# Latent attention: logits of two heads at a time with the rotary parts in the two halves of the array, and the softmax weights turned one step later

## The chip, the cores and the metric

One NeuronCore of one Trainium2 chip runs one program. The metric is device time in microseconds (us) of one launch; lower is better. The engines are named as in the profile: PE is TensorE (its weight loads stand apart as PEld), DVE is VectorE, ACT is ScalarE, POOL is GpSimd, SP issues most DMAs. Engines run their own instruction streams and wait for each other on semaphores.

## What is computed

The kernel computes two blocks of two layers each on one sequence of 256 tokens with 16 meta tokens ahead of it (T = 272 columns). The change touches the second block's latent attention alone: eight heads, each with a part of 128 channels without rotation ("nope") and a rotary part of 64 channels, whose key is shared by all heads.

```python
def mla_mixer(hn, w_q_a, q_a_norm_g, w_q_b, w_o, k, v, cos, sin, chunk_id, valid_key):
    cq = rmsnorm_2(hn @ w_q_a, q_a_norm_g)
    q = (cq @ w_q_b).reshape(B, L, MLA_HEADS, MLA_NOPE + MLA_ROPE)
    q = jnp.concatenate([q[..., :MLA_NOPE], apply_rope(q[..., MLA_NOPE:], cos, sin)], axis=-1)
    q = q * ((MLA_NOPE + MLA_ROPE) ** -0.5)
    for qb in range(L // Q_BLOCK):
        s, e = qb * Q_BLOCK, (qb + 1) * Q_BLOCK
        sc = jnp.einsum('bqhd,bkhd->bhqk', q[:, s:e], k[:, :e]).astype(jnp.float32)
        sc = jnp.where(mask[None, None], sc, MASK_VALUE)
        p = jax.nn.softmax(sc, axis=-1).astype(v.dtype)
        outs.append(jnp.einsum('bhqk,bkhd->bqhd', p, v[:, :e]))
    return jnp.concatenate(outs, axis=1).reshape(B, L, MLA_HEADS * MLA_V) @ w_o
```

## The kernel before

Everything is written by hand: each engine has its own function, the order of its instructions is the order of the code, and every dependence is a semaphore wait. Large products go by "units" of weights: SP loads a slab, ACT copies it to a rounded form (`hi`, L1204), DVE makes the rest (`lo`, L1800), and PE multiplies (L601, L603, L605 in `chunk`; L664 to L666 in `rows`). ACT and DVE run ahead of PE by up to five and four units, then wait for PE.

PSUM has eight banks in two rings of four. The class `Banks` hands them out in turns: the n-th `take` of a ring waits on PE until the bank of the (n-4)-th take has been emptied. The ring `lin` serves the unit products, the ring `aux` (`small` in the code of PE) the small steps of attention.

Latent attention runs as a loop over steps t = 0 to 12, written separately for PE, ACT and DVE; POOL has a loop over heads. On PE a step holds, in this order:

- a unit product: for t < 8 the queries of head t (`chunk(("mn", t))`, 18 matmuls), after that a slice of the output projection (`rows`, 24 matmuls, head t-8). Step 2 has the units of the rotary queries of heads 4 to 7 (`("mr", 1, 0)`, `("mr", 1, 1)`) ahead of it, with the logits of head 0 between them.
- `attended`, head t-4: weights times values (L932), into a bank that ACT and DVE empty (`y_hi`, L1499; `y_lo`, L2130).
- `weights_turned`, head t-3: four transposes of the softmax weights, into two banks: L915 and L917 into the first, which ACT empties (L1494), L919 and L921 into the second, which DVE empties (`rest_turned`, L2121, L2124).
- `mla_logits`, head t-1: for each of two blocks of queries (144 and 272 keys) one matmul of the nope part (L1095) and one of the rotary part (L1096). All are fp32, and each shows as two MATMUL records. The rotary matmul also spans all 128 rows: the rotary queries of two heads lie one above the other in `m_qr`, and the key tile `m_km[:, head % 2]` has zeros in the other head's half.

The logits of a head then pass through `mla_highest` on DVE (mask and largest, L2492, L2495, L2498), the exponentials on ACT (L1721, two with a sum each), the reciprocal on DVE (L2503), the division on POOL (L2583, L2584), and only then the turning on PE. The bank of the logits is free when the second exponential has ended. ACT copies the queries of a head to SBUF at the end of its step (L1733).

The order on ACT in step t is: `hi` of one unit, the turned weights of head t-4, `y_hi` of head t-5, the exponentials of head t-2, the copy of the queries of head t. On DVE: `lo`, reciprocal of head t-3, rest of the turned weights of head t-4, `y_lo` of head t-5, `mla_highest` of head t-2. Since PE makes the logits of head t-1 in step t, ACT and DVE handle in their step t what PE made in its step t-1.

The first block's sparse attention has a step that is built as the change builds this one: `index_heads` (L877) makes the products of two heads in turns, one with its 64 channels in the lower rows, one in the upper.

Of the kernel before, what the change touches and what calls it, by code (L numbers as in the profile page):

```python
# [13 lines left out]
P = 128  # L14
# [8 lines left out]
NKEY = (144, 272)  # L23
# [100 lines left out]
def build(nc, A, out):  # L124
    ctx = ExitStack()
    with ctx:
# [137 lines left out]
        m_qr = ar(4, TQ)  # L264
# [299 lines left out]
        def _(e):  # L564
# [79 lines left out]
            def rows(stage, x, ks):  # L644

                nonlocal n_mm
                u = len(unit_end)

                parts = [ks[:-1], ks[-1:]] if len(ks) > 1 else [ks]
                for j, part in [(2 * b + c, part) for b in range(KC // 2) for part in parts for c in range(2)]:
                    if ks[0] == 0 and j % 2 == 0:
                        lin.take(w, (stage, "sum", j // 2), stage + "o", 2)
                    ps = lin.bank((stage, "sum", j // 2))[:, (j % 2) * TQ:(j % 2) * TQ + TQ]
                    for k in part:
                        q = k - ks[0]
                        hi, lo = unit_hi(u + q), unit_lo(u + q)
                        w.wait_ge(s_hi, u + q + 1)
                        w.wait_ge(s_lo, u + q + 1)  # L660
                        w.wait_ge(x.s_hi, k + 1)
                        w.wait_ge(x.s_lo, k + 1)
                        ps_, own, rest = (in_turns(v) for v in (ps, x.hi[:, k, NM:T], x.lo[:, k, NM:T]))
                        e.matmul(ps_, hi[:, j, :], own, start=(k == 0 and j % 2 == 0), stop=False)  # L664
                        e.matmul(ps_, hi[:, j, :], rest, start=False, stop=False)  # L665
                        i = e.matmul(ps_, lo[:, j, :], own, start=False,  # L666
                                     stop=(k == KC - 1 and j % 2 == 1))
                    if part[-1] == ks[-1] and (j == KC - 1 or (ks[-1] == KC - 1 and j % 2 == 1)):
                        i.then_inc(s_mm, 1)
                        n_mm += 1  # L670
                        lin.filled[(stage, "sum", j // 2)] = n_mm
                unit_end.extend([n_mm] * len(ks))

            def small(key, by, steps=1):
                return aux.take(w, key, by, steps)

            def done(i, key):
                nonlocal n_ax
                i.then_inc(s_ax, 1)
                n_ax += 1  # L680
                aux.filled[key] = n_ax
# [228 lines left out]
            def weights_turned(stage, hd, E, pe, s_p):  # L910

                E0, E1 = (E[:, KEYS[b]] for b in range(2))
                ps = small((stage + "P", hd, 0), "A")
                w.wait_ge(s_p, 3 * hd + 1)
                e.transpose(ps[:, 0:P], E0[:, 0:P], ident)  # L915
                w.wait_ge(s_p, 3 * hd + 2)
                done(e.transpose(ps[:, P:2 * P], E1[:, 0:P], ident), (stage + "P", hd, 0))  # L917
                ps = small((stage + "P", hd, 1), "D")
                e.transpose(ps[:, P:2 * P], E1[:, P:2 * P], ident)  # L919
                w.wait_ge(s_p, 3 * hd + 3)  # L920
                done(e.transpose(ps[0:2 * NM, 0:P], pe.rearrange("p a n -> p (a n)"), ident), (stage + "P", hd, 1))  # L921

            def attended(stage, hd, vt, pt):
                key = (stage + "V", hd)
                ps = small(key, stage)
                for b in range(2):
                    w.wait_ge(*aux.emptied((stage + "P", hd, b)))
                w.wait_ge(*aux.emptied((stage + "v", hd)))
                w.wait_ge(*aux.emptied(stage + "late"))
                to = (ps[:, 0:TQ], ps[:, P:TQ], ps[:, 0:TQ].rearrange("p (a n) -> p a n", a=2)[:, :, 64:P])  # L930
                for g in range(3):
                    i = e.matmul(to[g], vt[:, g, hd * P:(hd + 1) * P], pt[:, QOFF[g]:QOFF[g + 1]],  # L932
                                 start=(g == 0), stop=(g == 2))
                done(i, key)
# [148 lines left out]
                keys_in_rows(("mv", c), tmp[4 + c % 2], *lin.emptied(("mv", c)))  # L1083

            def mla_logits(hd):
                w.wait_ge(*lin.emptied(("mn", hd)))
                w.wait_ge(*lin.emptied(("mK", hd)))
                w.wait_ge(s_qr, hd // 4 + 1)
                w.wait_ge(s_qs, 4 * (hd // 4) + 4)
                w.wait_ge(s_km, 4)  # L1090
                ps = small(("mL", hd), "A")
                for b in range(2):
                    n = NKEY[b]
                    blk = slice(b * P, (b + 1) * P)
                    e.matmul(ps[:, KEYS[b]], m_q[hd % 3][:, blk], m_KT[:, hd, 0:n], start=True, stop=False)  # L1095
                    i = e.matmul(ps[:, KEYS[b]], m_qr[:, hd // 2, blk], m_km[:, hd % 2, 0:n], start=False, stop=True)  # L1096
                done(i, ("mL", hd))

            together([("ma", 0), ("ma", 1)], x, NM, T, lambda: total(("n", 6), "A", s_ssq[6], 13, ssq[0], T))
            for c in range(4):  # L1100
# [17 lines left out]
            for t in range(13):  # L1118
                if t == 2:
                    chunk(("mr", 1, 0), "D", x_cq, NM, T)  # L1120
                    mla_logits(0)
                    chunk(("mr", 1, 1), "D", x_cq, NM, T)
                if t < 8:
                    chunk(("mn", t), "A", x_cq, NM, T)
                else:
                    rows("m", y_mla, [t - 8])
                if 0 <= t - 4 < 8:
                    attended("m", t - 4, m_vt, m_pt[(t - 4) % 2])
                if 0 <= t - 3 < 8:
                    weights_turned("m", t - 3, m_E[(t - 3) % 4], m_pe[(t - 3) % 4], s_mp)  # L1130
                if 1 <= t - 1 < 8:
                    mla_logits(t - 1)
            rows("m", y_mla, [5, 6, 7])


# [52 lines left out]
        def _(e):  # L1188
# [307 lines left out]
            def y_hi(stage, hd, signal):  # L1496
                key = (stage + "V", hd)
                w.wait_ge(*aux.full(key))
                e.activation(ah[:, hd, NM:T], aux.bank(key)[:, 0:TQ], ACT.Copy).then_inc(signal, 1)  # L1499
# [203 lines left out]
            hi()  # L1703
            hi()
            mla_v(7)
            for t in range(13):
                hi()
                if t < 2:
                    late_in_rows("m", m_vt, range(4 * t, 4 * t + 4))
                if 0 <= t - 4 < 8:  # L1710
                    weights_turned("m", t - 4, m_pt[(t - 4) % 2])
                if 0 <= t - 5 < 8:
                    y_hi("m", t - 5, s_myh)
                hd = t - 2
                if 0 <= hd < 8:
                    key = ("mL", hd)
                    w.wait_ge(s_mmax, 5 * hd + 5)
                    if hd >= 4:
                        w.wait_ge(*aux.full(("mP", hd - 4, 1)))
                    for b in range(2):  # L1720
                        i = e.activation(m_E[hd % 4][:, KEYS[b]], aux.bank(key)[:, KEYS[b]], ACT.Exp,  # L1721
                                         bias=m_stat[:, 1, 2 * hd + b:2 * hd + b + 1], scale=192.0 ** -0.5,
                                         accum_out=m_stat[:, 2, 2 * hd + b:2 * hd + b + 1])
                    i.then_inc(aux.empties(key, "A"), 1)
                if t == 2:
                    hi()
                    hi()
                if t < 8:
                    key = ("mn", t)
                    w.wait_ge(*lin.full(key))  # L1730
                    if t >= 3:
                        w.wait_ge(*aux.full(("mL", t - 3)))
                    e.activation(m_q[t % 3], lin.bank(key)[:, 0:TQ], ACT.Copy).then_inc(lin.empties(key, "A"), 1)  # L1733
# [35 lines left out]
        def _(e):  # L1769
# [735 lines left out]
            lo()  # L2505
            lo()
            q_rope(0)
            for t in range(13):

                if t == 3:  # L2510
                    mla_highest(1)
                lo()
                if t == 2:
                    mla_highest(0)
                    lo()
                    mla_inverse(0)
                    q_rope(1)
                if t == 3:
                    mla_inverse(1)
                    lo()  # L2520
                if 2 <= t - 3 < 8:
                    mla_inverse(t - 3)
                if 0 <= t - 4 < 8:
                    rest_turned("m", t - 4, m_pt[(t - 4) % 2])
                if 0 <= t - 5 < 8:
                    y_lo("m", t - 5, s_myh)
                if 2 <= t - 2 < 8:
                    mla_highest(t - 2)
            rows_h("m", s_mout, 7, lambda k: G(gcol["norm_ffn_g_2"] + 8 + k))


# [370 lines left out]
```

## Time and profile before

| | |
|---|---|
| median of 3 runs | 1350.17 us (1350.08 to 1350.35) |
| profiled execution | 1350.41 us |
| span of its trace, first to last instruction | 1348.6 us |
| outside the span | 1.8 us |
| PE busy | 1341.5 us, 99% of the span |
| DVE, ACT, POOL busy | 75%, 53%, 22% |
| PE in the chain that ended last | 99% |
| latent attention, steps 0 to 12 | about 1092 to 1147 us on the trace |

A row of a timeline has the start, the length, engine, line, operation, tiles, shapes and how many instructions were merged into it, then in brackets the idle time before and who ended it. The length of a PE row is modelled and includes the way through the array, so that lengths overlap: what a matmul costs in a stream is the distance from its start to the next start.

### The profile page before, as it was taken

What the parts mean: (1) busy time and instruction counts of PE and PEld (TensorE: products, weight loads), DVE (VectorE), ACT (ScalarE), POOL (GpSimd) and SP (SyncE); (2) the same over time, 40 slices, a digit from 0 to 9 for tenths busy, and PEclk for the clock granted to TensorE, in tenths of its full rate; (3) what the DMA queues carried; (4) which work ended last, traced back from release to release, by engine and by line L of the source; (5) the groups of instructions that cost most, each with busy time, mean ns of one, the idle gap of its engine ahead of it and who ended that gap; (6) DMA issues with size and microseconds to landing.
All of it is one profiled execution on the core that took longest, in us unless ns stands there. A gap on an engine that the chain in (4) does not pass through costs nothing.

```text
span 1348.6 us, 24729 instructions
## 1 busy us (share of the span) xinstructions
PE 1341.5 (99%) x9873; PEld 1281.3 (95%) x9873; DVE 1009.2 (75%) x1613; ACT 708.1 (53%) x1167; POOL 296.7 (22%) x313
## 2 busy tenths in 40 slices
PE   9999999999999999999999999999999999999998
PEld 9999999999999888899999999999999999988886
DVE  6788766655997988888877876766557885898843
ACT  7565544444756555544444664544445565655543
POOL 1136000023152000132366744000022533120000
PEclk9999999999999999999999999999999999999999
DMA  8334665665443655555443455555554653566552
GB/s 280 126 125 157 193 188 186 194 187 161 135 159 128 218 190 191 170 200 187 160 139 126 154 187 160 187 168 177 172 172 145 191 157 127 168 202 192 193 183 77
DMA packets 220457, 229.72 MB, mean 170 GB/s; under 512 B 13664, under 2 KB 207704, under 8 KB 220344
## 3 DMA queue, kind: packets, MB, share of 16 engines
q1 hardware_dynamic: 219232, 226.24, 52.7%
q10 hardware_dynamic: 1112, 1.90, 0.6%
q8 instruction: 80, 1.31, 0.4%
q14 instruction: 33, 0.27, 0.1%
HBM read 226.80 MB, written 1.33 MB: 169 GB/s over the span
## 4 chain that ended last, share of the span: by engine, by line
PE 99%; DMA 0%; issue 0%; DVE 0%; ACT 0%; ACTq 0%; DVEq 0%
PE ps L605 28%; PE ps L603 21%; PE ps L601 20%; PE ps L598 14%; PE ps L1163 2%; PE ps L1162 2%; PE ps L1164 2%; PE ps L664 1%; PE ps L666 1%; PE ps L665 1%; PE ps L932 1%; PE ps L802 1%; PE ps L1007 1%; PE ps L790 0%; PE ps L1095 0%; PE ps L889 0%
## 5 line engine op out<-in xcount | busy, mean ns | idle before, releaser
L1204 ACT ACTIVATE uh<-raw 128x1024 fp32r<-128x1024 f32 (+4 forms) x452 | 446.7, 999 | 433.5 <-PE ps L605 372.9
L1800 DVE TENSOR_TENSOR ul<-raw,uh 128x1024 fp32r<-128x1024 f32 (+3 forms) x448 | 528.3, 1187 | 130.0 <-PE ps L605 82.1
L605 PE MATMUL ps<-xx,ul 128*128 128x272 f32 (+1 forms) x2136 | 603.1, 282 | 0.0
L601 PE MATMUL ps<-xx,uh 128*128 128x272 f32 (+1 forms) x1448 | 419.1, 289 | 0.0
L603 PE MATMUL ps<-xx,uh 128*128 128x272 f32 (+1 forms) x1448 | 414.9, 287 | 0.0
L605 PEld LDWEIGHTS ps<-xx,ul 128*128 128x128 f32 x2136 | 402.3, 188 | 0.0
L601 PEld LDWEIGHTS ps<-xx,uh 128*128 128x128 f32 x1448 | 272.4, 188 | 3.0 <-issue 1.7
L603 PEld LDWEIGHTS ps<-xx,uh 128*128 128x128 f32 x1448 | 272.6, 188 | 0.8
L605 PE MATMUL ps<-aa,ul 128*128 128x272 f32 (+1 forms) x920 | 260.7, 283 | 0.0
L598 PE MATMUL ps<-xx,uh 128*128 128x512 f32 x704 | 244.7, 393 | 0.0
L601 PE MATMUL ps<-aa,uh 128*128 128x272 f32 (+1 forms) x788 | 226.7, 288 | 0.0
L603 PE MATMUL ps<-aa,uh 128*128 128x272 f32 (+1 forms) x788 | 225.4, 286 | 0.0
L605 PEld LDWEIGHTS ps<-aa,ul 128*128 128x128 f32 x920 | 173.3, 188 | 0.0
L598 PEld LDWEIGHTS ps<-xx,uh 128*128 128x128 f32 x704 | 132.0, 187 | 30.4
L601 PEld LDWEIGHTS ps<-aa,uh 128*128 128x128 f32 x788 | 148.2, 188 | 1.0 <-issue 0.7
L603 PEld LDWEIGHTS ps<-aa,uh 128*128 128x128 f32 x788 | 148.4, 188 | 0.2
L1812 DVE TENSOR_TENSOR tmp<-ps,rbc 128x272 f32<-128x272 f32 x112 | 49.0, 439 | 79.6 <-PE ps L605 79.2
L2605 POOL TENSOR_TENSOR ssq<-h 128x272 f32<-128x272 f32 (+1 forms) x5 | 7.5, 1496 | 425.8 <-DVE h L1841 293.3
L1891 DVE TENSOR_REDUCE tmp<-ps 128x256 f32<-128x512 f32 x88 | 60.6, 689 | 19.1 <-PE ps L605 16.9
L2605 POOL TENSOR_TENSOR sqt<-h 128x272 f32<-128x272 f32 (+1 forms) x25 | 39.3, 1571 | 83.6 <-DVE h L1841 61.0
L1308 ACT ACTIVATE aa<-tmp 128x272 fp32r<-128x272 f32 (+1 forms) x88 | 37.3, 424 | 26.0 <-DVE tmp L1911 24.4
L1222 ACT ACTIVATE xx<-h,gains 128x272 fp32r<-128x272 f32 (+1 forms) x48 | 23.9, 515 | 44.8 <-DVE h L1841 40.8
(343 smaller groups left out, 1645.6 us busy)
## 6 DMA issues: line engine op xcount, KB each, us to landing
raw<-in_ffn_w SPq DMA_DIRECT2D x62, 1024.0 KB, 5.3
raw<-in_ffn_w_in SPq DMA_DIRECT2D x44, 1024.0 KB, 5.2
raw<-in_ret_w_in SPq DMA_DIRECT2D x24, 1024.0 KB, 5.1
raw<-in_ffn_w_out SPq DMA_DIRECT2D x16, 1024.0 KB, 5.7
raw<-in_gla_w_in SPq DMA_DIRECT2D x11, 1024.0 KB, 5.1
raw<-in_ret_w_o SPq DMA_DIRECT2D x8, 1024.0 KB, 5.2
raw<-in_dsa_w_in SPq DMA_DIRECT2D x7, 1024.0 KB, 5.5
raw<-in_ffn_w_out SPq DMA_DIRECT2D x8, 768.0 KB, 5.0
```

Source lines behind the costliest of these rows:

```text
L598: e.matmul(ps.rearrange("p (a n) -> p a n", a=2), hi[:, k, :], x.pair[:, :, k0 + j, n0:n1], start=first and j == 0, stop=False)
L601: e.matmul(in_turns(ps[:, 0:n1 - n0]), hi[:, k, :], in_turns(x.hi[:, k0 + j, n0:n1]), start=first and j == 0, stop=False)
L603: e.matmul(in_turns(ps[:, 0:n1 - n0]), hi[:, k, :], in_turns(x.lo[:, k0 + j, n0:n1]), start=False, stop=False)
L605: i = e.matmul(in_turns(ps[:, 0:n1 - n0]), lo[:, k, :], in_turns(x.hi[:, k0 + j, n0:n1]), start=False, stop=last and j == len(ks) - 1)
L1162: e.matmul(to, y.hi[:, k, tokens], own, start=False, stop=False)
L1163: e.matmul(to, y.hi[:, k, tokens], rest, start=False, stop=False)
L1204: i = e.activation(unit_hi(u)[:, :, cols], a, ACT.Copy)
L1308: e.activation(ffn_rows(f)[:, 0, c, n0:T], tmp[2 * c % 6][:, 0:n], ACT.Copy).then_inc(s_fh, 1)
L1800: i = e.tensor_tensor(unit_lo(u)[:, :, cols], a, unit_hi(u)[:, :, cols].bitcast(F32), ALU.subtract)
L1812: e.tensor_tensor(dst, lin.bank(key)[:, 0:T - n0], rbc[:, n0:T], ALU.mult).then_inc(lin.empties(key, "D"), 1)
L1891: e.tensor_reduce(t, lin.bank(key).rearrange("p (a n) -> p n a", a=2), AX, ALU.add).then_inc(lin.empties(key, "D"), 1)
L2605: e.tensor_tensor(sq if k else total, src, src, ALU.mult).then_inc(s_ssq[i], 1)
```

## The change

PE makes the logits of heads in pairs: 0 and 1 in step 2, 2 and 3 in step 4, 4 and 5 in step 6, 6 and 7 in step 8, right behind the unit product and ahead of `attended` and `weights_turned`. A pair takes two banks of the ring at once. First come the four nope matmuls, then the rotary ones, which now have 64 rows each and alternate between the lower and the upper half. `weights_turned` and `attended` move one step later on every engine; POOL is unchanged. Loops on ACT and DVE get a fourteenth step, without a unit.

```diff
             def mla_logits(hd):
-                w.wait_ge(*lin.emptied(("mn", hd)))
-                w.wait_ge(*lin.emptied(("mK", hd)))
+                heads = (hd, hd + 1)
...
-                ps = small(("mL", hd), "A")
+                banks = [small(("mL", a), "A") for a in heads]
+                for a, ps in zip(heads, banks):
+                    w.wait_ge(*lin.emptied(("mn", a)))
+                    w.wait_ge(*lin.emptied(("mK", a)))
+                    for b in range(2):
+                        e.matmul(ps[:, KEYS[b]], m_q[a % 3][:, b * P:(b + 1) * P], m_KT[:, a, 0:NKEY[b]], start=b == 0,
+                                 stop=False)
                 for b in range(2):
-                    n = NKEY[b]
-                    blk = slice(b * P, (b + 1) * P)
-                    e.matmul(ps[:, KEYS[b]], m_q[hd % 3][:, blk], m_KT[:, hd, 0:n], start=True, stop=False)
-                    i = e.matmul(ps[:, KEYS[b]], m_qr[:, hd // 2, blk], m_km[:, hd % 2, 0:n], start=False, stop=True)
-                done(i, ("mL", hd))
+                    for m, (a, ps) in enumerate(zip(heads, banks)):
+                        half = slice(64 * m, 64 * m + 64)
+                        i = e.matmul(ps[:, KEYS[b]], m_qr[half, a // 2, b * P:(b + 1) * P], m_km[half, m, 0:NKEY[b]],
+                                     start=False, stop=b == 1)
+                        if b:
+                            done(i, ("mL", a))
...
+                if t in (4, 6, 8):
+                    mla_logits(t - 2)
+                if 0 <= t - 5 < 8:
+                    attended("m", t - 5, m_vt, m_pt[(t - 5) % 2])
                 if 0 <= t - 4 < 8:
-                    attended("m", t - 4, m_vt, m_pt[(t - 4) % 2])
-                if 0 <= t - 3 < 8:
-                    weights_turned("m", t - 3, m_E[(t - 3) % 4], m_pe[(t - 3) % 4], s_mp)
-                if 1 <= t - 1 < 8:
-                    mla_logits(t - 1)
+                    weights_turned("m", t - 4, m_E[(t - 4) % 4], m_pe[(t - 4) % 4], s_mp)
...
-            for t in range(13):
-                hi()
+            for t in range(14):
+                if t < 13:
+                    hi()
...
-                if 0 <= t - 4 < 8:
-                    weights_turned("m", t - 4, m_pt[(t - 4) % 2])
                 if 0 <= t - 5 < 8:
-                    y_hi("m", t - 5, s_myh)
-                hd = t - 2
-                if 0 <= hd < 8:
+                    weights_turned("m", t - 5, m_pt[(t - 5) % 2])
+                if 0 <= t - 6 < 8:
+                    y_hi("m", t - 6, s_myh)
+                for hd in ((t - 2,) if t in (2, 3) else (t - 2, t - 1) if t in (4, 6, 8) else ()):
...
-                if 2 <= t - 2 < 8:
+                if t in (4, 6, 8):
                     mla_highest(t - 2)
+                    mla_highest(t - 1)
```

Two places show what moves. The first is PE in step 6. Here ps4 to ps7 are the banks of the ring `aux`. Before, the logits of head 4 (step 5) stand behind the turning of head 2:

```order
L915 MATMUL ps5<-cst,arena 128x128 [waits s_mp]
L917 MATMUL ps5<-cst,arena 128x128 [waits s_mp]
L919 MATMUL ps6<-cst,arena 128x128
L921 MATMUL ps6<-cst,arena 32x128 [waits s_mp]
L1095 MATMUL ps7<-arena 128x144 [waits s_qs,s_aux_act,s_qr,s_lin_act]
L1096 MATMUL ps7<-arena 128x144
L1095 MATMUL ps7<-arena 128x272
L1096 MATMUL ps7<-arena 128x272
```

Now the rotary parts of heads 4 and 5 (L1100, banks ps4 and ps5) are followed by `attended` of head 1 and the turning of head 2, whose second half goes into ps4:

```order
L1100 MATMUL ps4<-arena 128x144
L1100 MATMUL ps5<-arena 128x144
L1100 MATMUL ps4<-arena 128x272
L1100 MATMUL ps5<-arena 128x272
L932 MATMUL ps6<-arena 128x256 [waits s_aux_dve,s_aux_act]
L932 MATMUL ps6<-arena 128x128
L932 MATMUL ps6<-arena 128x2x64
L915 MATMUL ps7<-cst,arena 128x128 [waits s_mp]
L917 MATMUL ps7<-cst,arena 128x128 [waits s_mp]
L919 MATMUL ps4<-cst,arena 128x128 [waits s_aux_act]
L921 MATMUL ps4<-cst,arena 32x128 [waits s_mp]
```

The turning of head 2 moved behind the logits of two heads, and its L919 takes a bank that ACT has to empty first.

The second place is ACT from step 4 to the turned weights of step 5. Before (L1733 copies queries, L1204 is `hi`, L1494 empties turned weights, L1721 is an exponential), from the end of step 3:

```order
L1733 ACTIVATE arena<-ps 128x256 [waits s_ax,s_mm]
L1204 ACTIVATE uh<-raw 128x1024 [waits s_raw1]
L1494 ACTIVATE arena<-ps 128x256 [waits s_ax]
L1721 ACTIVATE arena<-ps,arena 128x144 [waits s_mmax]
L1721 ACTIVATE arena<-ps,arena 128x272
L1733 ACTIVATE arena<-ps 128x256 [waits s_mm]
L1204 ACTIVATE uh<-raw 128x1024
L1494 ACTIVATE arena<-ps 128x256 [waits s_ax]
```

Now (the same lines are six further down):

```order
L1739 ACTIVATE arena<-ps 128x256 [waits s_ax,s_mm]
L1210 ACTIVATE uh<-raw 128x1024 [waits s_raw1]
L1727 ACTIVATE arena<-ps,arena 128x144 [waits s_mmax]
L1727 ACTIVATE arena<-ps,arena 128x272
L1727 ACTIVATE arena<-ps,arena 128x144 [waits s_mmax]
L1727 ACTIVATE arena<-ps,arena 128x272
L1739 ACTIVATE arena<-ps 128x256 [waits s_ax,s_mm]
L1210 ACTIVATE uh<-raw 128x1024
L1500 ACTIVATE arena<-ps 128x256 [waits s_ax]
```

The first turned weights (head 0) stood ahead of the exponentials of head 2; they now stand behind those of heads 2 and 3, the copy of the queries of head 4 and a `hi`.

## Rows read from the trace of the kernel before

**Rows 1.** The page: span and busy times.
```profile
span 1348.6 us, 24729 instructions
PE 1341.5 (99%) x9873; PEld 1281.3 (95%) x9873; DVE 1009.2 (75%) x1613; ACT 708.1 (53%) x1167; POOL 296.7 (22%) x313
```
**Rows 2.** Waits of PE: engine, line, who is waited for; us, times, longest.
```profile
PE ps L732 <- DVE small L1940: 1.0, 1, 1.0
```
**Rows 3.** Timeline of PE: logits of head 0, then a unit product.
```profile
1098.38 0.41 PE L1095 MATMUL ps<-arena 128*128 128x144 f32 x2
1098.62 0.41 PE L1096 MATMUL ps<-arena 128*128 128x144 f32 x2
...
1099.33 0.62 PE L1096 MATMUL ps<-arena 128*128 128x272 f32 x2
...
1099.90 0.28 PE L603 MATMUL ps<-aa,uh 128*128 128x256 f32 x1
```
**Rows 4.** Timeline of PE: products of two index heads, 64 rows each.
```profile
350.87 0.28 PE L605 MATMUL ps<-xx,ul 128*128 128x256 f32 x1
351.07 0.97 PE L877 MATMUL ps<-arena 64*128 64x144 f32 x8
351.98 0.39 PE L601 MATMUL ps<-aa,uh 128*128 128x272 f32 x1
...
352.33 0.28 PE L605 MATMUL ps<-aa,ul 128*128 128x272 f32 x1
```
**Rows 5.** Timeline of PE: step 4, from attended to the logits of head 3.
```profile
1111.44 1.04 PE L932 MATMUL ps<-arena 128*128 128x256 f32 x6
1112.31 0.27 PE L915 MATMUL ps<-cst,arena 128*128 128x128 f32 x1
...
1112.64 0.27 PE L921 MATMUL ps<-cst,arena 128*32 128x128 f32 x1
1112.98 0.48 PE L1095 MATMUL ps<-arena 128*128 128x144 f32 x2
1113.30 0.41 PE L1096 MATMUL ps<-arena 128*128 128x144 f32 x2
```
**Rows 6.** Timeline of PE: last logits of step 6, attended of step 7.
```profile
1123.67 0.62 PE L1096 MATMUL ps<-arena 128*128 128x272 f32 x2
...
1124.24 0.28 PE L603 MATMUL ps<-aa,uh 128*128 128x256 f32 x1
...
1126.23 1.04 PE L932 MATMUL ps<-arena 128*128 128x256 f32 x6
```
**Rows 7.** Timelines of DVE and of ACT: what the logits of step 6 set off.
```profile
1124.37 0.18 DVE L2492 MEMSET ps<- 64x64 f32 x2 [0.43 <-PE ps L1096]
...
1125.21 0.17 DVE L2498 TENSOR_SCALAR arena<-arena 128x2 f32<-128x2 f32 x1
...
1125.41 0.38 ACT L1721 ACTIVATE arena<-ps,arena 128x144 f32<-128x144 f32 x1 [1.93 <-DVE arena L2498]
...
1126.15 0.20 ACT L1721 ACTIVATION_READ_ACCUMULATOR arena<-ps,arena 128x1 f32 x1
```
**Rows 8.** Timeline of ACT: end of head 2's exponentials, and what follows.
```profile
1112.63 0.20 ACT L1721 ACTIVATION_READ_ACCUMULATOR arena<-ps,arena 128x1 f32 x1
...
1112.99 1.06 ACT L1204 ACTIVATE uh<-raw 128x1024 fp32r<-128x1024 f32 x1
1113.94 0.39 ACT L1494 ACTIVATE arena<-ps 128x256 f32<-128x256 f32 x1
```
**Rows 9.** Timelines of ACT and of DVE: queries of head 3, last units of step 3.
```profile
1108.41 0.38 ACT L1733 ACTIVATE arena<-ps 128x256 f32<-128x256 f32 x1
...
1108.63 1.82 DVE L1800 TENSOR_TENSOR ul<-raw,uh 128x768 fp32r<-128x768 f32 x2
```
**Rows 10.** Timelines of PE and DVE: end of the sparse attention of block one.
```profile
419.73 0.36 PE L664 MATMUL ps<-aa,uh 128*128 128x256 f32 x1
...
420.50 0.42 DVE L2130 TENSOR_TENSOR aa<-ps,aa 128x256 fp32r<-128x256 f32 x1 [2.15 <-ACT aa L1499]
```

More of the change, by code:

```diff
@@ L2507, in _ @@
             q_rope(0)
-            for t in range(13):
+            for t in range(14):
                 if t == 3:
                     mla_highest(1)
-                lo()
+                if t < 13:
+                    lo()
                 if t == 2:
@@ L2522, in _ @@
                     mla_inverse(t - 3)
-                if 0 <= t - 4 < 8:
-                    rest_turned("m", t - 4, m_pt[(t - 4) % 2])
                 if 0 <= t - 5 < 8:
-                    y_lo("m", t - 5, s_myh)
-                if 2 <= t - 2 < 8:
+                    rest_turned("m", t - 5, m_pt[(t - 5) % 2])
+                if 0 <= t - 6 < 8:
+                    y_lo("m", t - 6, s_myh)
+                if t in (4, 6, 8):
                     mla_highest(t - 2)
+                    mla_highest(t - 1)
             rows_h("m", s_mout, 7, lambda k: G(gcol["norm_ffn_g_2"] + 8 + k))
```

## The prediction

> **What bounds the kernel now.** I read the page first. PE is busy for 1341.5 of 1348.6 us [rows 1]. The list of PE's waits has three entries, 1.7 us together, the longest 1.0 us at the start of the program [rows 2], none in latent attention. So PE's stream sets the time, and whatever is added to or taken from it shows in full: nothing behind latent attention has slack in which a later PE could catch up. Then I read the timeline around the code that changes, PE's starts first, then what DVE and ACT do between the logits and the moment at which their bank and the engine are free. A start is read against the next start, since lengths overlap.
>
> **Units of cost on PE.** Logits of one head: from 1098.38 to 1099.90, less the 0.12 that the L601 in between takes, 1.40 us [rows 3]. Nope and rotary matmuls have the same shapes, so half, 0.70, is rotary. Attended: 1111.44 to 1112.31, 0.87. A transpose: 0.11 (1112.31 to 1112.64 are three), turning a head 0.44 [rows 5]. A unit product of a query: 1124.24 to 1126.23 plus its first matmul, 2.10 [rows 6].
>
> **Part 1: rotary parts with 64 rows, in turns.** The trace has the same thing with the same shapes in the sparse attention: L877, eight records for two heads [rows 4]. From the L605 at 350.87 to that at 352.33 are 1.46 us; three ordinary matmuls of 0.12 are in it, so the group costs 1.10. Two heads' rotary parts cost 1.40 now. The gain is 0.30 a pair, 4 pairs, **1.2 us**. Bounds: nothing gained (64 rows bring no more than the trace's own cost at both ends of the group) is 0; full overlap would leave 0.70 and gain 0.70 a pair, 2.8 in all. I take the row of the same shapes; its two entries lie next to products of 256 and 272 columns, as they will here.
>
> The matmul before the group is followed by its first L877 after 0.20 instead of 0.12, and the last of the group and the L601 after it also take longer than usual [rows 4]. The Trainium skill, "TensorEngine Tiling (Array Packing)", section "Key Properties", says that changing the tiling mode drains TensorE; the trace agrees, and puts the price of going in and out, with weight loads that are not hidden, at 1.10 - 0.70 = 0.4 us. The Trainium skill, "TensorE: Matmul & The Clock Gate", section "Measured speedup vs the span model", would put a group of two tiles at hardly more than one matmul's length, which makes the gain 2.8; by the drain and the row it is 1.2.
>
> **Part 2: a wait that goes.** In step 4 the logits of head 3 start at 1112.98 where 1112.75 was due, and their first two records take 0.32 where head 0's took 0.24 [rows 3, 5]: they wait for their bank, whose exponentials (head 2) end at 1112.83 [rows 8]. The pair of heads 2 and 3 takes banks that were free long before. Gain **0.3**. The same place gives the price of a restart: PE starts 0.15 after ACT's end and loses 0.07 more, 0.22 in all.
>
> **Part 3: how late the logits' banks and ACT come free.** Call T the start of PE's next instruction after a pair. The last rotary record ends, by its modelled length, 0.06 after T (351.07 + 0.97 against 351.98 [rows 4]); both heads of a pair are complete only then. DVE's memset starts 0.08 after the logits' end (1123.67 + 0.62 to 1124.37), its chain runs to 1125.38, 1.01 us; ACT starts 0.03 later and ends at 1126.35, 0.94 [rows 6, 7]. So the first head's bank is free at T + 0.06 + 0.08 + 1.01 + 0.03 + 0.94 = **T + 2.12**. The second head's chain on DVE follows at T + 1.06, ends at T + 2.07, its exponentials at **T + 3.04**. Behind them stand on ACT the copy of queries, `hi` and the turned weights, which took 1.50 from the end of the exponentials (1112.83 to 1114.33 [rows 8]): the turned weights are out at **T + 4.54**. Before, one head's exponentials stood there, of logits of the step before, and this chain was done before PE asked.
>
> Where PE meets this (the order listing shows each wait):
> - **Step 5, attended of head 0.** It needs the turned weights of head 0, which ACT empties only behind the exponentials of heads 2 and 3. PE gets there after 0.10 of exposed weight load, turning 0.44 and a unit 2.10: T + 2.64. It goes on at T + 4.54 + 0.22 = T + 4.76. Wait **2.1**.
> - **Step 6, L919 of head 2.** Its bank is that of the logits of head 4, made just before. PE arrives after 0.10 + 0.87 + 0.22: T + 1.19. It goes on at T + 2.12 + 0.22 = T + 2.34. Wait **1.15**.
> - **Step 7, attended of head 2.** Again ACT's chain, T + 4.76; PE arrives at T + 2.34 + 0.22 + 2.10 = T + 4.66. Wait **0.1**.
> - **Step 8, L919 of head 4.** As in step 6, **1.15**. In step 9 no query is copied and the slice of the projection has 24 matmuls instead of 18, 0.7 us more: no wait.
>
> Behind each waiting PE instruction stands everything that PE does afterwards; nobody waits for it meanwhile but the engines that run ahead. Sum of the waits: 2.1 + 1.15 + 0.1 + 1.15 = **4.5**.
>
> **What costs nothing, and why.** The pair of heads 2 and 3 needs the queries of head 3. PE comes to it at 1098.38 + 2.50 (pair 0) + 8.43 (four units) + 0.70 = 1110.0; ACT's copy ended at 1108.79 [rows 9] and moves 1.0 to 1.1 with the logits of head 0, which are complete that much later. With the restart that is 1109.9 to 1110.1: up to 0.1 if the cover fails. DVE has finished its two units at 1110.45 [rows 9], so with the shift and one more unit (0.9) at about 1111.5, before the pair's logits at 1111.8. The division on POOL has a step more for odd heads. The banks of `attended` are asked back one step earlier by the second logits of a pair; `y_lo` is then about 0.9 us old. At the end attended of head 7 stands right ahead of the last slices; the sparse attention has that order already: its slices start at 419.73, the values are ready at 420.92, and head 7's slice comes twelve matmuls of 0.12 on, at 421.2 [rows 10]. The units of weights are made four and more products ahead and no queue of DMAs is passed.
>
> **Sum.** -1.2 - 0.3 + 4.5 = **+3.0 us**. The profiled execution has a span of 1348.6 and took 1350.41, 1.8 outside; its span would be 1351.6. It lies 0.24 above the median of the runs, 1350.17, so the median becomes **1353.2**.
>
> **Rivals.**
> - *The rotary groups overlap in full.* Gain 2.8 instead of 1.2, the waits stay: +1.4, 1351.6. For it: the mechanism is the one meant. Against: L877 with the same shapes [rows 4]. The span model of the Trainium skill's page "TensorE: Matmul & The Clock Gate" would give this.
> - *ACT is out of the way in step 5*, because the exponentials come sooner than DVE's chain of 1.01 a head lets me think (it decides if ACT's turned weights come before T + 2.6): the first wait falls away, +0.9, 1351.1. Against: ACT's order is fixed in the program and rows 7 are steady.
> - *The waits are hidden altogether*, the other side of no change: the bank of the logits is free within T + 1.2. Then -1.2 - 0.3 = -1.5, 1348.7, and with full overlap -3.1, 1347.1, faster by over 0.2%. It would need exponentials done in half the time that rows 7 show.
> - *More waiting than counted*: `hi` and `lo` come late in steps 5 to 9, since ACT stands 2 us longer in each even step, or the queries of head 3 are late, or PE's granted clock falls after a pause of 2 us. One more wait of the size of a bank wait: +4.2 to +5.0, about 1354.8. Against: a lead of four units, some 8 us.
> - *The change does not do what it says* (the two halves run one after the other): rotary parts cost 1.4 + 0.3 a pair, +1.2 instead of -1.2: +5.4, 1355.6. L877 speaks against.
>
> **How the numbers follow.** Forecast 0.74, full overlap 0.08, ACT free 0.06, hidden 0.04, more waiting 0.06, no overlap 0.02. The forecast's own range: each of the two large kinds of wait may be off by 0.3 to 0.5 and the gain by 0.3, 1352.2 to 1354.2. The range that should hold 8 in 10 takes in full overlap and part of the added waits: 1351.4 to 1354.6. A measurement of this kernel can tell 0.2%, 2.7 us, from no change. The forecast of +3.0 lies just beyond: of its 0.74 I give 0.51 to over 2.7 and 0.23 to less. Slower: 0.51 + 0.08 = 0.59. Same: 0.23 + 0.08 + 0.06 + most of hidden = 0.39. Faster: 0.02.
>
> **What would show it.** In the timeline of PE: L1100 groups of eight records that cost 1.1 us with the matmul behind; a pause of about 2.1 us ahead of L932 in step 5, released by ACT's L1500; pauses of about 1.15 ahead of L919 in steps 6 and 8, released by ACT's L1727; no pause ahead of the logits in step 4. In the list of waits PE on ACT, 4 to 4.5 us in all. I would be wrong in the mechanism if L919 came without a pause, in the size if DVE's chain for two heads took other than 2 us, and in the gain if L1100 groups came closer to 0.7.

## The result and the profile after

The changed kernel took 1353.51 us (median of 11 runs, 1353.14 to 1353.85), the kernel before 1350.38 beside it (11 runs, 1350.08 to 1351.06): a ratio of 1.0023, 95% interval 1.0015 to 1.0031, **3.1 us slower**. Forecast were 3.0 more and 1353.2.

From the page of the kernel after: the span, and the busy times that answer to [rows 1].

```profile
span 1351.5 us, 24732 instructions
PE 1339.6 (99%) x9873; PEld 1276.3 (94%) x9873; DVE 1009.2 (75%) x1613; ACT 707.6 (52%) x1167; POOL 297.5 (22%) x313
```

The span grew by 2.9 while PE's busy time fell by 1.9 (the overlapping halves leave less of it covered). So time was not added to PE's work but to its idle time. The list of PE's waits names the places (engine and line, who is waited for: us in all, times, longest):

```profile
PE ps L932 <- ACT arena L1500: 2.0, 1, 2.0
PE ps L919 <- ACT arena L1727: 1.6, 2, 0.8
PE ps L732 <- DVE small L1946: 1.0, 1, 1.0
```

The third stands in [rows 2] too; the two above it are new, and are the ones that the prediction named: attended on the turned weights, and L919 on the exponentials. The list is short of the whole loss, since it leaves out the 0.06 to 0.08 by which the next distance grows when PE starts again behind a wait (a restart, below), small waits, and the modelled end of the matmul before. The timeline gives the rest.

**How the stage is measured in all that follows.** Small pauses elsewhere (at the start of the program, at L1021) differ between executions by up to 1 us, as much as some of the effects looked for. So I take the distance from the start of the first logits to L688, the sum for the norm behind latent attention, in the timeline of PE. Of after:

```profile
1098.22 1.57 PE L1095 MATMUL ps<-arena 128*128 128x144 f32 x8
...
1166.03 0.38 PE L688 MATMUL ps<-ssq,ones 128*128 128x256 f32 x1
```

67.82 us from row to row (worked out from unrounded starts, as all such distances below). In the kernel before it is from 1098.38 [rows 3] to 1163.20, 64.82. Behind L688 every profile has the same 185.4 us to the end: the stage's difference, **+3.00**, reaches the end in full. A stage is read from one execution of each kernel; for all nine changed kernels its difference from the kernel before lies within about 0.3 of the difference of the medians.

**The groups of 64 rows.** The first pair in the timeline of PE, after:

```profile
1099.71 0.97 PE L1100 MATMUL ps<-arena 64*128 64x144 f32 x8
1100.62 0.38 PE L601 MATMUL ps<-aa,uh 128*128 128x256 f32 x1
1100.84 0.28 PE L603 MATMUL ps<-aa,uh 128*128 128x256 f32 x1
```

From 1098.22 to the L603 at 1100.84, less one L601 of 0.12, is 2.50 for two heads. Before it was 2 x 1.40 [rows 3]. The gain is 0.30 a pair, 1.2 in all, and the first L1100 comes 0.09 late, as in [rows 4].

**The three kinds of place in which PE waits.** Timeline of PE, after: attended of head 0 (step 5), the turning in step 6, attended of head 2 (step 7), the turning in step 8; the brackets hold the idle time and who ended it.

```profile
1116.29 0.89 PE L932 MATMUL ps<-arena 128*128 128x256 f32 x4 [1.96 <-ACT arena L1500]
...
1122.19 1.14 PE L932 MATMUL ps<-arena 128*128 128x256 f32 x6
...
1123.28 0.27 PE L917 MATMUL ps<-cst,arena 128*128 128x128 f32 x1
1124.38 0.33 PE L919 MATMUL ps<-cst,arena 128*128 128x128 f32 x1 [0.82 <-ACT arena L1727]
...
1126.62 0.28 PE L605 MATMUL ps<-aa,ul 128*128 128x256 f32 x1
1126.93 0.67 PE L932 MATMUL ps<-arena 128*128 128x256 f32 x2
...
1135.72 0.33 PE L919 MATMUL ps<-cst,arena 128*128 128x128 f32 x1 [0.82 <-ACT arena L1727]
```

L917 to L919 is 1.10 where a transpose takes 0.11: a pause of 0.98, and 0.06 to 0.08 more for the restart. L605 to L932 is 0.31 instead of 0.12. And the cause of the first pause, in the timeline of ACT:

```profile
1113.76 0.38 ACT L1727 ACTIVATE arena<-ps,arena 128x144 f32<-128x144 f32 x1
...
1114.50 0.20 ACT L1727 ACTIVATION_READ_ACCUMULATOR arena<-ps,arena 128x1 f32 x1
1114.60 0.38 ACT L1739 ACTIVATE arena<-ps 128x256 f32<-128x256 f32 x1
1114.86 1.06 ACT L1210 ACTIVATE uh<-raw 128x1024 fp32r<-128x1024 f32 x1
1115.81 0.39 ACT L1500 ACTIVATE arena<-ps 128x256 f32<-128x256 f32 x1
```

The exponentials of the second head, the copy of queries, the `hi` of a unit, and only then the turned weights (L1500), out at about 1116.2; PE starts at 1116.29. This is the queue that the prediction set up from [rows 8].

### The profile page after: what moved, and what is told of

It is laid out like the page before. It is cut to its first block, busy times and chain, and to the rows that moved or that the text cites. A ratio compares the mean times of both kernels' runs of the same rounds, so it can differ in the third digit from the quotient of the medians.

```text
span 1351.5 us, 24732 instructions
## 1 busy us (share of the span) xinstructions
PE 1339.6 (99%) x9873; PEld 1276.3 (94%) x9873; DVE 1009.2 (75%) x1613; ACT 707.6 (52%) x1167; POOL 297.5 (22%) x313
## 4 chain that ended last, share of the span: by engine, by line
PE 98%; DMA 0%; DVE 0%; ACT 0%; issue 0%; SPq 0%; DVEq 0%
PE ps L605 27%; PE ps L603 20%; PE ps L601 20%; PE ps L598 14%; PE ps L1169 2%; PE ps L1170 2%; PE ps L1168 2%; PE ps L664 1%; PE ps L666 1%; PE ps L665 1%; PE ps L932 1%; PE ps L802 1%; PE ps L1007 1%; PE ps L790 0%; PE ps L889 0%; PE ps L1095 0%
## 5 line engine op out<-in xcount | busy, mean ns | idle before, releaser
L605 PE MATMUL ps<-xx,ul 128*128 128x272 f32 (+1 forms) x2136 | 603.1, 282 | 0.0
L601 PE MATMUL ps<-xx,uh 128*128 128x272 f32 (+1 forms) x1448 | 419.1, 289 | 0.0
L603 PE MATMUL ps<-xx,uh 128*128 128x272 f32 (+1 forms) x1448 | 414.9, 287 | 0.0
L605 PEld LDWEIGHTS ps<-xx,ul 128*128 128x128 f32 x2136 | 402.3, 188 | 0.0
L601 PEld LDWEIGHTS ps<-xx,uh 128*128 128x128 f32 x1448 | 272.4, 188 | 3.0 <-issue 1.7
L603 PEld LDWEIGHTS ps<-xx,uh 128*128 128x128 f32 x1448 | 272.6, 188 | 0.8
L605 PE MATMUL ps<-aa,ul 128*128 128x272 f32 (+1 forms) x920 | 260.6, 283 | 0.0
L601 PE MATMUL ps<-aa,uh 128*128 128x272 f32 (+1 forms) x788 | 225.8, 287 | 0.0
L603 PE MATMUL ps<-aa,uh 128*128 128x272 f32 (+1 forms) x788 | 225.4, 286 | 0.0
L605 PEld LDWEIGHTS ps<-aa,ul 128*128 128x128 f32 x920 | 173.3, 188 | 0.0
L601 PEld LDWEIGHTS ps<-aa,uh 128*128 128x128 f32 x788 | 148.2, 188 | 1.2 <-issue 1.1
L603 PEld LDWEIGHTS ps<-aa,uh 128*128 128x128 f32 x788 | 148.4, 188 | 0.0
```

The costliest lines, as they stand in the source:

```text
L601: e.matmul(in_turns(ps[:, 0:n1 - n0]), hi[:, k, :], in_turns(x.hi[:, k0 + j, n0:n1]), start=first and j == 0, stop=False)
L603: e.matmul(in_turns(ps[:, 0:n1 - n0]), hi[:, k, :], in_turns(x.lo[:, k0 + j, n0:n1]), start=False, stop=False)
L605: i = e.matmul(in_turns(ps[:, 0:n1 - n0]), lo[:, k, :], in_turns(x.hi[:, k0 + j, n0:n1]), start=False, stop=last and j == len(ks) - 1)
```

## The experiments

Eight kernels ran. Three questions: are the 0.30 a pair and the waits really separate terms; is it the queue on ACT that makes the waits; and can pairs be had without them? Beside experiments 1 to 4 the kernel before had 1350.64 (30 runs), beside 5 and 6 1350.76 (20), beside 7 and 8 1350.69 (19).

### 1. Halves without a partner

The kernel before, with the rotary part of each head in its 64 rows, behind its nope part. No pairs, no later step.

```
+                half = slice(64 * (hd % 2), 64 * (hd % 2) + 64)
 ...
-                    i = e.matmul(ps[:, KEYS[b]], m_qr[:, hd // 2, blk], m_km[:, hd % 2, 0:n], start=False, stop=True)
+                for b in range(2):
+                    i = e.matmul(ps[:, KEYS[b]], m_qr[half, hd // 2, b * P:(b + 1) * P], m_km[half, hd % 2, 0:NKEY[b]],
+                                 start=False, stop=b == 1)
```

> The kernel before, one head at a time, but the rotary matmuls have 64 rows each (the half of their head) and stand behind the two nope matmuls of the head. Theory (the gain comes from two halves running at once, and each change between 128 and 64 rows costs): the four records of a head cost the same 0.70 us as with 128 rows, plus about 0.3 us for going in and out: 8 x 0.3 = +2.4 us on the kernel before. Rival (64 rows are cheaper by themselves, or the change of rows is free): 0 or less. In the trace a group of four records and the matmul behind it should cost about 1.0 us.

Measured: 1353.04 (10 runs), ratio 1.0020 (1.0011 to 1.0030); the stage 67.53, **+2.71**. Timeline of PE, head 0, then the turning and head 3's logits in step 4:

```profile
1097.88 0.86 PE L1094 MATMUL ps<-arena 128*128 128x144 f32 x4
1098.67 0.97 PE L1097 MATMUL ps<-arena 64*128 64x144 f32 x4
1099.57 0.39 PE L601 MATMUL ps<-aa,uh 128*128 128x256 f32 x1
1099.79 0.28 PE L603 MATMUL ps<-aa,uh 128*128 128x256 f32 x1
...
1113.36 0.27 PE L921 MATMUL ps<-cst,arena 128*32 128x128 f32 x1
1113.47 0.87 PE L1094 MATMUL ps<-arena 128*128 128x144 f32 x4
```

1097.88 to 1099.79, less 0.12, is 1.79 where the row for a head before gives 1.40. The 64-row group from 1098.67 to 1099.57 is 0.90 for four records, and the pair of the kernel after takes 0.91 for eight. The stage gives the same price once a second term is seen: head 3's logits follow the turning after 0.11, so the wait of 0.30 that [rows 5] show there is gone, and eight groups cost 2.71 + 0.30, 0.38 each. So a record of 64 rows is no cheaper than one of 128, going in and out costs 0.38 to 0.40, and the whole gain of a pair is the second head's records, 0.70, less that. The 0.30 is the difference of two terms, as the prediction had it.

### 2. Pairs with all rows

The kernel after, with the rotary part on 128 rows again, as before the change.

```
-                        half = slice(64 * m, 64 * m + 64)
-                        i = e.matmul(ps[:, KEYS[b]], m_qr[half, a // 2, b * P:(b + 1) * P], m_km[half, m, 0:NKEY[b]],
+                        i = e.matmul(ps[:, KEYS[b]], m_qr[:, a // 2, b * P:(b + 1) * P], m_km[:, m, 0:NKEY[b]],
```

> The changed kernel with its rotary matmuls over all 128 rows again, all else as it is. Theory: the halves give 0.30 us a pair, so this is 1.2 us slower than the changed kernel, +4.3 on the kernel before, and the three kinds of wait stay as they are (2.2, 1.06 twice, 0.27). Rival (full overlap, rotary pairs at 0.70): 2.8 us slower than the changed kernel, +5.9.

Measured: 1353.94 (9 runs), ratio 1.0026 (1.0016 to 1.0035); the stage 68.40, **+3.58 on before but only +0.59 on after**, where 1.2 was expected. So half of what the halves bring does not reach the stage. The timelines of PE and of DVE in step 6 show how:

```profile
1123.27 1.04 PE L932 MATMUL ps<-arena 128*128 128x256 f32 x6
...
1125.09 0.33 PE L919 MATMUL ps<-cst,arena 128*128 128x128 f32 x1 [0.56 <-ACT arena L1726]
```
```profile
1123.05 0.18 DVE L2497 MEMSET ps<- 64x64 f32 x2 [3.62 <-PE ps L1099]
```

And the same memset, timeline of DVE, in the kernel after:

```profile
1122.34 0.19 DVE L2498 MEMSET ps<- 64x64 f32 x2 [3.56 <-PE ps L1100]
```

With all rows DVE starts 0.22 ahead of PE's L932: the first head's last record is two records of 0.23 ahead of the second's, so it is complete while PE still works on the second. With the halves both end together, and DVE starts 0.15 behind L932 (1122.19). The waits are counted from there: L919 loses 0.8 instead of 1.06 twice, attended of head 0 1.9 instead of 2.20. A small new wait comes for the queries of head 3, 0.26 in two pieces from 1109.98 on, which the prediction had put at up to 0.1. Terms: -0.3 + 1.9 + 0.8 + 0.2 + 0.8 + 0.26 = +3.7, measured +3.58.

The new wait comes by way of DVE. Timeline of DVE, its four copies of the rotary queries, here and in the kernel after:

```profile
1104.87 3.10 DVE L2490 TENSOR_TENSOR arena<-tmp 32x256 f32<-32x256 f32 x4
```
```profile
1104.44 2.59 DVE L2491 TENSOR_TENSOR arena<-tmp 32x256 f32<-32x256 f32 x4
```

Three of the four take 0.87 here and two in the kernel after, the others 0.40 to 0.45; the long ones are those that start while POOL's own copies run (from 1105.13 here, from 1105.03 after). With that, head 1's exponentials and ACT's copy of head 3's queries end 0.60 later (1110.31 for 1109.71), while PE asks only 0.36 later. That POOL slows the copies is read from the traces, not tested.

### 3. The turned weights ahead of the unit

The kernel after, with ACT's `hi` of steps 5 and 7 behind the turned weights and ahead of `y_hi`.

```
-                if t < 13:
+                if t < 13 and t not in (5, 7):
                     hi()
 ...
+                if t in (5, 7):
+                    hi()
```

> The changed kernel; only on ACT, in steps 5 and 7, the copy of the turned weights stands ahead of the unit copy (1.06 us) instead of behind it. Theory (attended of heads 0 and 2 waits for ACT's queue: exponentials, queries, unit, turned weights): the wait of step 5 falls from 2.2 to about 1.15 and that of step 7 from 0.27 to 0, together -1.3 us, +1.8 on the kernel before; the waits of L919 stay at 1.06. Rival (the wait is for the bank of attended, or for DVE's half of the turned weights): no change, +3.1.

Measured: 1352.50 (10 runs), ratio 1.0014 (1.0005 to 1.0023); the stage 66.77, **-1.05 on after**, where 1.3 was expected. Timeline of all engines at the first pause:

```profile
1115.10 0.39 ACT L1500 ACTIVATE arena<-ps 128x256 f32<-128x256 f32 x1
...
1115.28 0.27 DVE L2132 COPY arena<-ps 128x128 f32<-128x128 f32 x1
...
1115.70 0.67 PE L932 MATMUL ps<-arena 128*128 128x256 f32 x2 [1.13 <-DVE arena L2132]
```

ACT is done at 1115.49, DVE's half of the turned weights at 1115.55, and the row names DVE. The pause shrank from 2.12 to 1.29 and then met the next engine: DVE's own queue (two chains of about 1 us, then a `lo` of 1.2) is nearly as long as ACT's. The pause in step 7 is gone; the two at L919 are unchanged at 0.98, as they should be, since the first head's exponentials stand ahead of any `hi`. So the `hi` in ACT's queue is the cause of 0.8 of the first pause. What makes the other 1.29 was not taken apart: ahead of the turned weights ACT still has two heads' exponentials and the copy of queries, DVE two chains and a `lo`.

### 4. The later step alone

The kernel before, with attended and the turning one step later on PE, ACT and DVE, heads one by one, all rows. The part on PE:

```
+                if 0 <= t - 5 < 8:
+                    attended("m", t - 5, m_vt, m_pt[(t - 5) % 2])
                 if 0 <= t - 4 < 8:
-                    attended("m", t - 4, m_vt, m_pt[(t - 4) % 2])
-                if 0 <= t - 3 < 8:
-                    weights_turned("m", t - 3, m_E[(t - 3) % 4], m_pe[(t - 3) % 4], s_mp)
+                    weights_turned("m", t - 4, m_E[(t - 4) % 4], m_pe[(t - 4) % 4], s_mp)
```

> The kernel before with the turning and attended one step later on all engines, and logits of one head at a time with 128 rows. Theory (the later step by itself costs nothing, since no exponentials of the same step come between; it takes away the wait of head 3's logits for the exponentials of head 2): -0.3 us on the kernel before, no pause of PE over 0.1 us in steps 4 to 12. Rival (the later step is what brings the waits): +2 to +4.

Measured: 1350.11 (10 runs), ratio 0.9996 (0.9987 to 1.0005); the stage 64.52, **-0.30**, all of it the wait of head 3's logits in step 4 [rows 5] that is gone. The later step costs nothing by itself: the waits come from the pair, where it stands.

### 5. and 6. Pairs behind the turning

Can PE be made to do something between a pair and the bank's next use? In experiment 5 PE does attended, then the turning, then the pair, so that the next unit stands behind the logits and L919 takes its bank a whole step later. The second bank of a pair is taken only when its nope part comes. ACT and DVE handle attended and the turned weights in the same step as PE, first these small steps, then the unit; DVE makes the reciprocals of a pair together.

```
-                if t in (4, 6, 8):
-                    mla_logits(t - 2)
                 ...
+                if t in (4, 6, 8):
+                    mla_logits(t - 2)
```
```
+                    y_hi("m", t - 5, s_myh)
+                if 0 <= t - 4 < 8:
+                    weights_turned("m", t - 4, m_pt[(t - 4) % 2])
+                if t >= 4:
+                    hi()
```

> The changed kernel with another order: on PE the logits of a pair stand behind attended and the turning of their step, and the second head's bank is taken only after the first head's nope matmuls; ACT and DVE handle attended and the turned weights of a step in the same step, ahead of the unit, and then the exponentials. Theory (the waits come from what stands behind the exponentials, the gain from the halves): no bank is asked for within 3 us of the logits in it and ACT's queue is clear, so the waits of 4.6 us go, but for up to 0.2 us each in steps 6 and 8, where the second head's bank waits for y_lo: -1.1 to -1.5 us on the kernel before, about 1349. Rival (PE waits because the exponentials are made two at a time, wherever they stand): +1 to +3.

Experiment 6 is experiment 5 with the rotary part on all rows (the edit of experiment 2).

> As the run with the pairs behind attended and the turning, but with rotary matmuls over all 128 rows. Theory: 1.2 us slower than that, -0.3 to +0.3 on the kernel before. If the halves gave 2.8 us: +1.3 to +1.7.

Measured: experiment 5 1350.25 (11 runs), ratio 0.9996 (0.9987 to 1.0006), the stage 64.53, **-0.29**, where -1.3 was expected. Experiment 6 1351.44 (11 runs), ratio 1.0007 (0.9998 to 1.0016), the stage 65.73, **1.20 more** than experiment 5. That is 0.30 a pair: with nothing waiting behind the pair the halves bring their full gain.

All pauses at L932 and L919 are gone. But experiment 5 has a new one further on, in head 7's slice of the output projection. Timelines of PE and DVE:

```profile
1149.17 0.42 DVE L2140 TENSOR_TENSOR aa<-ps,aa 128x256 fp32r<-128x256 f32 x1 [2.19 <-ACT aa L1507]
...
1149.51 2.35 DVE L1810 TENSOR_TENSOR ul<-raw,uh 128x1024 fp32r<-128x1024 f32 x2
...
1149.77 0.28 PE L666 MATMUL ps<-aa,ul 128*128 128x256 f32 x1
...
1150.83 0.35 PE L664 MATMUL ps<-aa,uh 128*128 128x256 f32 x1 [0.78 <-ACT uh L1212]
```

The unit (`lo`, L1810) now stands behind `y_lo` (L2140), which comes after 2.19 of idle time, when ACT's `y_hi` (L1507) is done with attended. The L1810 row holds two units; the first, that of head 7's slice, starts at 1149.51 and ends at 1150.72. PE starts at 1150.83, 0.94 late. The row names ACT's L1212, but its copy of this unit ended at 1150.01; DVE's ended last. The terms are -1.2 - 0.3 + 0.94 and twice 0.13 for the second bank of a pair, -0.30, beside -0.29 measured.

### 7. The unit first again from step 9 on

Experiment 5, with DVE's `lo` ahead of its small steps again from step 9 on.

```
-                if t < 4:
+                if t < 4 or t > 8:
                     lo()
 ...
-                if t >= 4:
+                if 4 <= t <= 8:
                     lo()
```

> The kernel with the pairs behind attended and the turning, but from step 9 on DVE makes its unit ahead of y_lo and the turned weights again. In the run before it, PE paused 0.94 us ahead of the last slices, and DVE had only just ended the unit of head 7's slice, which stood behind y_lo of head 7 there. Theory (that pause is the unit, and it hid the gain): it goes, the stage is 1.2 to 1.3 us shorter than in the kernel before (64.82 us from the first logits to the sum of the next norm), and the kernel about 1.2 us faster. Rival (the pause is for y_lo of head 7): it stays or turns into one for y_lo, -0.3.

Measured: 1349.62 (11 runs), ratio 0.9993 (0.9984 to 1.0002), the stage 63.84, **-0.98 on before** and -0.69 on experiment 5, where -1.2 to -1.3 on before was expected. The pause of 0.94 is gone, which shows its cause. The two pauses of 0.13 for the second bank remain, and a third of 0.26 in all has come in the feed forward:

```profile
1159.03 0.28 PE L605 MATMUL ps<-xx,ul 128*128 128x256 f32 x1
1159.33 0.47 PE L598 MATMUL ps<-xx,uh 128*128 128x512 f32 x1
```
```profile
1158.20 0.98 DVE L1817 SCALAR_TENSOR_TENSOR xx<-h,gains,xx 128x256 fp32r<-128x256 f32 x1
```

0.30 where 0.12 is the rule: the product waits for DVE's normed input, out at 1159.18. -1.2 - 0.3 + 0.26 + 0.26 = -0.98, as measured. This is the fastest kernel by its median, 1.07 under the kernel before, but the interval still holds no change. Its profile has a span of 1348.7 beside 1348.6 before, no shorter, in part because the wait at L1021, far ahead of the stage, is 0.8 there and 0.2 in the kernel before. It was 0.9 in experiment 5, but 0.2 in experiment 6, which has the same order on ACT and DVE. "Issue" is all that the profile says of it, and its cause stays open.

### 8. Not in turns

The kernel after, all rotary matmuls of one head, then all of the other.

```
-                for b in range(2):
-                    for m, (a, ps) in enumerate(zip(heads, banks)):
+                for m, (a, ps) in enumerate(zip(heads, banks)):
+                    for b in range(2):
```

> The changed kernel with the two halves not in turns: both rotary matmuls of the first head, then both of the second. Theory (halves overlap only where neighbours in the stream lie in different halves; one such border is left): the group costs nearly 1.4 + 0.4 less one short overlap, so 0.4 to 0.6 us a pair more than in turns, 1.6 to 2.4 over four pairs, less what the first head's earlier end gives back in the waits behind it (up to 0.4 each in steps 6 and 8). Rival (PE finds the overlap by itself in any order): no change against the changed kernel, +3.1 on the kernel before.

Measured: 1353.98 (8 runs), ratio 1.0026 (1.0016 to 1.0036); the stage 67.82, **that of the kernel after**. My theory fell. Timeline of PE:

```profile
1097.98 1.57 PE L1095 MATMUL ps<-arena 128*128 128x144 f32 x8
1099.48 0.98 PE L1100 MATMUL ps<-arena 64*128 64x144 f32 x8
1100.39 0.38 PE L601 MATMUL ps<-aa,uh 128*128 128x256 f32 x1
...
1122.03 1.14 PE L932 MATMUL ps<-arena 128*128 128x256 f32 x6
```
```profile
1122.17 0.19 DVE L2498 MEMSET ps<- 64x64 f32 x2 [3.59 <-PE ps L1100]
```

The group takes 0.91, as in turns. In the program the order is 144, 272 keys of one head, then 144, 272 of the other; the records come in pairs of the same shape, two to each start, 13 to 15 ns apart where the kernel after has 7. A record does not name its half; that each such pair is one of each head follows from the order of the shapes. DVE is a second witness: it starts on the first head 0.14 behind PE's L932 in step 6, as in the kernel after (0.15). Had the first head's records run ahead of the second's, it would have been ready earlier, as in experiment 2.

## Why the prediction was right

| step | forecast | measured |
|---|---|---|
| halves, four pairs | -1.2 | -1.2 (2.50 for 2.80, four times) |
| wait of head 3's logits | -0.3 | -0.30 (experiment 4) |
| step 5, attended of head 0 | 2.1 | 2.20 |
| step 6, L919 | 1.15 | 1.06 |
| step 7, attended of head 2 | 0.1 | 0.27 |
| step 8, L919 | 1.15 | 1.06 |
| sum | +3.0 | +3.1 from these, +3.00 for the stage |

**Halves.** The row of the same shapes elsewhere in the program [rows 4] was the right price. Full overlap (gain 2.8) did not come: the records do overlap in full, but experiment 1 shows what that leaves out, 0.38 to 0.39 a group for going in and out (0.39 between its rows, 0.38 by the stage). The Trainium skill, "TensorEngine Tiling (Array Packing)", section "Key Properties", says that a change of the tiling mode drains TensorE; the runs agree, in that time is lost at both ends of a group, and give the price. Taking the gain from a row of the same shapes, and not from full overlap, was worth 1.6 of the forecast. It decided the size and not the sign: with full overlap the waits still leave +1.4.

**Waits.** T + 2.12 for the first head's bank and T + 4.54 for the turned weights were up to 0.1 off. In the kernel after T is 1122.19. The first head's exponentials end at 1124.32, T + 2.13; PE goes on at 1124.38, T + 2.19, where T + 2.34 was forecast. What was mis-sized is the restart: 0.06 from ACT's end to the start of L919 and about 0.06 behind it, not 0.22. The turned weights are out at 1126.83, T + 4.64, 0.1 later than forecast. The slip is in DVE's second chain: it starts when the first ends, at T + 0.06 + 0.08 + 1.01 = T + 1.15 (1123.35, T + 1.16, in the trace), and the prediction wrote T + 1.06 and left out the 0.08. In step 7, where arrival and release differ by little, that 0.1 and PE's earlier arrival (it waited 0.09 less at L919) turn 0.1 into 0.27. Over the four places the misses (+0.1, -0.09, +0.17, -0.09) nearly cancel in the sum: that much is luck.

**Interaction.** The sum treats halves and waits as separate. Experiment 2 shows that they are not: by making both heads ready at the same, later, moment the halves lengthen the waits by 0.86 (0.31 in step 5, 0.26 in each of steps 6 and 8, 0.03 in step 7). The 0.26 for the queries of head 3, which only experiment 2 has, counts for them. Of their 1.2 that leaves 0.6. In the kernel after this is inside the measured waits, because the prediction counted T from the row of L877, where both heads end together as well. Had I priced the halves as "pairs with and without", I would have been 0.6 off.

**Cover.** No pause came ahead of the pair of heads 2 and 3 in the kernel after, none in step 9, none at the end: as forecast. Experiment 2, where the queries of head 3 cost 0.26, shows how thin the first of these was: in the kernel after, ACT's copy ended 0.14 ahead of PE. Experiments 5 and 7 show that, with the pairs behind the turning, the cover at the end hangs on `lo` standing ahead of `y_lo`.

**Rivals.** "The change does not do what it says" falls with the groups of 0.91. "ACT is out of the way" falls with the row of L1500, and "hidden altogether" with both L919. "More waiting" did not come; PE's granted clock read 1.00 in every stretch from 1090 to 1140 us of the kernel after, behind the pause of 2 us too.

## What to carry to other kernels

When work is bundled (two heads instead of one), ask when the first part's result comes free and what PE does until it needs that buffer again: here the change saved 1.5 us, 1.2 by the halves and 0.3 by the later step, and cost 4.6 in waits. With the same bundle placed ahead of the long unit (experiment 7) the waits were 0.26, and 0.26 more further on. Two halves of the array in parallel are worth the second half's records less a fixed price for going in and out, so short groups bring little, and a half alone loses. And when steps are reordered for one engine, look at what stands ahead of the unit in a queue that runs ahead: behind a step that waits for PE it came 0.94 late (experiment 5).

## What the runs showed of the hardware

- **A matmul of 64 rows takes as long as one of 128**: 0.12 and 0.23 from start to start for 144 and 272 keys, in both. Going into and out of 64 rows cost 0.38 us a group by the stage of experiment 1, with the wait of 0.30 that went there counted.
- **The two halves overlap without being written in turns** (experiment 8): four records of the upper half, written behind four of the lower, start 13 to 15 ns after their partners. The Trainium skill, "TensorE: Matmul & The Clock Gate", section "The mechanism", calls matmuls strictly first in, first out; by that, the second head could not start ahead of the first one's last record, about 0.5 us in, and the group would be longer. The group took 0.91 as in turns, so these traces don't agree. Which half a record belongs to is inferred there from the order of shapes and from DVE's start, and only this one form was tried.
- **Both halves' results are ready together**: DVE starts on the first head's 0.15 behind the start of PE's next matmul, where with all rows it starts 0.22 ahead of it (experiment 2). Overlap shortens PE's time, not the time to the first result.
- **PE's restart behind a wait** took 0.06 to 0.15 from the recorded end of the releasing instruction (0.06 to 0.10 in the kernel after, behind ACT; 0.15 in experiments 3 and 7, behind DVE, and in the kernel before), and 0.06 to 0.08 more in the next distance.
